# First-kind feed-forward: the gate half by Strassen as well, the sums' low parts made by GpSimd from two sum buffers; mixer 2's last probabilities scaled by VectorE

## The chip, the cores and the metric

One Trainium2 chip, of which the program uses one core. The metric is device time in microseconds (us) of one execution, the median of several. Engines are named as in the profile: PE (TensorE's matmuls) and PEld (its weight loads), DVE (VectorE), ACT (ScalarE), POOL (GpSimd), SP (SyncE, which here only issues DMAs). SBUF is the on-chip working memory, PSUM the matmuls' accumulator, in eight banks.

## The reference

Two stacks of two layers each, on 512 tokens of 1024 features in float32. A layer of the first stack is feed-forward, mixer, feed-forward; a layer of the second is mixer, feed-forward with a short convolution. What the change touches is the first stack's feed-forward (four of them: two layers, two each) and the attention in the second stack's mixer:

```python
def swiglu(x, w_gate, w_up, w_down):          # 1024 -> 2816 -> 1024
    return (jax.nn.silu(x @ w_gate) * (x @ w_up)) @ w_down
...
f = swiglu(rmsnorm(x, ffn1_pre_g[l]), ffn1_w_gate[l], ffn1_w_up[l], ffn1_w_down[l])
x = x + FFN_RESIDUAL_WEIGHT * rmsnorm(f, ffn1_post_g[l])
...
# forgetting_attention, the second stack's mixer, one block of queries
s = jnp.where(mask, s, NEG_INF_2)
p = jax.nn.softmax(s, axis=-1)
return jnp.einsum("bhqk,bkhd->bqhd", p.astype(v.dtype), v[:, :end])
```

## The kernel before

Float32 products are made of three matmuls. Each operand is split into a high part (rounded to the matmul's own format, by ACT: a copy) and a low part (what the rounding left, by DVE: a subtraction), and a product is high x high, high x low and low x high. Weights stream from memory in pieces of 512 KB: SP loads one into `raw[0]` or `raw[1]`, ACT makes `whi`, DVE makes `wlo` (`split_hi`, `split_lo`, L638 and L645), and PE reads both. In the mixers POOL makes the low parts of most pieces, with the same instruction (`pool_mix1`, `pool_mix2`).

**A feed-forward of the first kind** (`pe_ffn`, `act_ffn`, `dve_ffn`) makes its 2816 hidden columns in eleven iterations of 256. An iteration `i` has four granules `q` of one piece each: 0 and 1 are the two halves (in depth) of the gate's columns, 2 and 3 those of up's. Granules of even `q` use buffer 0, of odd `q` buffer 1. PE handles a plain granule with 24 matmuls of 512 columns (`pe_up_granule`, L657 to L659). From iteration `FIRST` = 2 to `LAST` = 10 the up granules are done by Strassen's scheme in Winograd's form (`pe_strassen`, L708 to L710): two depth pairs with seven products each instead of eight, each product three matmuls, so 42 matmuls of 256 columns. It needs:

- sums of the activations, `tsum`, `thi`, `tlo`, made once per feed-forward (`t_sums`, `t_lo`, `t_hi`: four instructions each). Every Strassen granule waits for all four `t_lo`.
- sums of the piece's weight blocks, made for each granule by DVE in three dependent additions into the one buffer `wsum` (L1387, L1390, L1392: "the three sums" below), then split: `sumhi` by ACT (L1165), `sumlo` by DVE (L1397). `sumlo[1]` is the tensor `wlo[2]`. Three of the piece's four blocks are split themselves (768 of 1024 columns: L1177 on ACT, L1394 on DVE).
- the combination of the four PSUM banks into the result: ACT copies one corner out (`corner`, L1185), DVE adds four times, each time a PSUM operand to an SBUF operand (`combine`, L1417 to L1423).

Each engine runs its own instructions in the order in which they are written; semaphores tie the engines together. In an iteration of the loop DVE has, in this order: the three sums, split and `sumlo` of granule 3; the gate's scaling from PSUM (L1494); the splits of the next iteration's two gate granules (L645); the combination (`up`); sums, split and `sumlo` of the next granule 2; the product silu(gate) x up (`hidden`, L1507). ACT has the high parts, silu (L1204) and the corner. POOL has nothing in this loop. SP loads a buffer again when the split of the piece two granules earlier is done (`load_raw` waits for `weights_split`); ACT may overwrite `whi` and `sumhi` of a buffer when PE has finished the granule two earlier.

**Mixer 2** goes through twenty units of two heads by one query block. After a unit's exponentials (ACT, L2457) DVE inverts the two row sums (L2718) and ACT scales the probabilities (`norm`, L2447), before PE transposes them (L2294, L2296).

Of the kernel before, what the change touches and what calls it, by code (L numbers as in the profile page):

```python
# [328 lines left out]
def program(nc, I, out):  # L329
    with ExitStack() as ctx:  # L330
# [814 lines left out]
        def act_ffn(act, b, g, f):  # L1145
# [34 lines left out]
            def corner(i):  # L1180


                act.wait_ge(b.s.granules_done, gb + 4 * i + 4 + CR)
                act.wait_ge(b.s.hidden_free, f.ev(l) + 2 * i + 1 + CR)
                act.activation(S[0][:, SEQ // 2:SEQ], ps[:, 4, 0:SEQ // 2], ACT.Copy).then_inc(b.s.corner_out, 1)  # L1185
# [1914 lines left out]
```

## Time and profile before

| | us |
|---|---|
| median of 3 runs | 3313.84 (3313.59 to 3314.48) |
| the profiled execution: its time | 3314.5 |
| the profiled execution: its span | 3312.5 |
| PE busy | 3273.5 (99%) |
| DVE busy | 2000.5 (60%) |
| ACT busy | 1499.0 (45%) |
| POOL busy | 295.4 (9%) |

The profiled execution agrees with the median to 0.7 us. Times of rows count from the start of the span. A busy share over the whole span mixes ten stages, so the rows below are read from the stage that the change edits; the third of the four feed-forwards is taken as the example, whose loop over iterations 2 to 10 lies between 1052.51 and 1241.57 us. An instruction's duration in a row runs from its start to its end, and that includes time in which it stands started but held back.

### The profile page before, as it was taken

Reading aid. Unit: us, or ns where it says so; the run is one execution under the profiler, and the core shown is the slowest. Engines: PE = TensorE matmul, PEld = TensorE weight load, DVE = VectorE, ACT = ScalarE, POOL = GpSimd, SP = SyncE. Lnnn points to the kernel's source line nnn. Section 1 sums busy time; section 2 is a strip of 40 time slices with the busy share of each in tenths; the row PEclk is TensorE's granted clock in tenths of the full one; section 3 lists DMA queues with packets and bytes.
Section 4 is the critical chain, followed back from the end, with each engine's and each line's share of the span. In section 5 each row is a group of like instructions: output and inputs, shape, how many; then the busy total and the mean of one; then the engine's idle time right before and its main releaser. Section 6 shows DMA issues by size and latency. Waiting matters only on the chain.

```text
span 3312.5 us, 56195 instructions
## 1 busy us (share of the span) xinstructions
PE 3273.5 (99%) x22486; PEld 2942.4 (89%) x22486; DVE 2000.5 (60%) x2730; ACT 1499.0 (45%) x2560; POOL 295.4 (9%) x161
## 2 busy tenths in 40 slices
PE   8999999999999999999999999999999999999998
PEld 7888977889889998877888889889999998899998
DVE  6664556666627673656676627747664377476643
ACT  5333446543435333546543425565433355754432
POOL 1000122100010000122100002210000022100000
PEclk9999999999999999999999999999999999999999
DMA  4334321233332332311233332112232321222232
GB/s 121 101 99 133 106 58 58 71 97 100 98 104 84 101 98 94 107 58 58 71 101 97 99 104 70 52 61 77 89 95 88 104 65 49 71 77 89 89 94 85
DMA packets 330743, 287.56 MB, mean 87 GB/s; under 512 B 9697, under 2 KB 326201, under 8 KB 330581
## 3 DMA queue, kind: packets, MB, share of 16 engines
q1 hardware_dynamic: 328569, 281.02, 28.4%
q10 hardware_dynamic: 2012, 4.24, 0.3%
q8 instruction: 118, 1.93, 0.2%
q14 instruction: 44, 0.36, 0.0%
HBM read 283.10 MB, written 5.27 MB: 87 GB/s over the span
## 4 chain that ended last, share of the span: by engine, by line
PE 91%; DVE 4%; ACT 3%; DMA 1%; issue 1%; SPq 0%; ACTq 0%; DVEq 0%
PE ps L657 19%; PE ps L658 18%; PE ps L659 18%; PE ps L710 7%; PE ps L708 7%; PE ps L709 7%; PE ps L763 2%; PE ps L2206 2%; PE ps L2208 2%; PE ps L2207 2%; PE ps L767 1%; PE ps L1773 1%; PE ps L1817 1%; PE ps L1801 1%; DVE m_scan L2040 1%
## 5 line engine op out<-in xcount | busy, mean ns | idle before, releaser
L645 DVE TENSOR_TENSOR wlo<-raw,whi 128x1024 fp32r<-128x1024 f32 x340 | 407.1, 1197 | 788.0 <-ACT whi L638 785.1
L657 PE MATMUL ps<-xhi,whi 128*128 128x512 f32 (+2 forms) x2512 | 837.0, 333 | 0.0
L658 PE MATMUL ps<-xlo,whi 128*128 128x512 f32 (+2 forms) x2512 | 827.8, 330 | 0.0
L659 PE MATMUL ps<-xhi,wlo 128*128 128x512 f32 (+2 forms) x2512 | 825.0, 328 | 0.0
L638 ACT ACTIVATE whi<-raw 128x1024 fp32r<-128x1024 f32 (+1 forms) x421 | 434.7, 1035 | 658.7 <-PE ps L659 559.8
L657 PEld LDWEIGHTS ps<-xhi,whi 128*128 128x128 f32 x2512 | 473.0, 188 | 61.4 <-issue 19.2
L659 PEld LDWEIGHTS ps<-xhi,wlo 128*128 128x128 f32 x2512 | 472.5, 188 | 44.8
L658 PEld LDWEIGHTS ps<-xlo,whi 128*128 128x128 f32 x2512 | 473.4, 188 | 40.2 <-issue 0.5
L657 PE MATMUL ps<-hhi,whi 128*128 128x512 f32 (+2 forms) x1056 | 358.8, 340 | 0.0
L658 PE MATMUL ps<-hlo,whi 128*128 128x512 f32 (+2 forms) x1056 | 358.1, 339 | 0.0
L659 PE MATMUL ps<-hhi,wlo 128*128 128x512 f32 (+2 forms) x1056 | 357.8, 339 | 0.0
L846 POOL TENSOR_TENSOR S<-S 128x512 f32<-128x512 f32 (+5 forms) x58 | 79.5, 1371 | 2201.2 <-ACT S L877 2150.5
L645 POOL TENSOR_TENSOR wlo<-raw,whi 128x1024 fp32r<-128x1024 f32 (+1 forms) x81 | 204.5, 2525 | 721.4 <-ACT whi L638 721.4
L657 PEld LDWEIGHTS ps<-hhi,whi 128*128 128x128 f32 x1056 | 198.9, 188 | 24.5 <-issue 1.4
L659 PEld LDWEIGHTS ps<-hhi,wlo 128*128 128x128 f32 x1056 | 198.5, 188 | 24.4
L658 PEld LDWEIGHTS ps<-hlo,whi 128*128 128x128 f32 x1056 | 198.9, 188 | 22.7
L1177 ACT ACTIVATE whi<-raw 128x768 fp32r<-128x768 f32 x72 | 61.1, 848 | 255.2 <-PE ps L659 255.2
L710 PE MATMUL ps<-xhi,wlo 128*128 128x256 f32 (+2 forms) x584 | 163.7, 280 | 0.0
L2206 PE MATMUL ps<-xhi,whi 128*128 128x264 f32 x480 | 143.8, 300 | 1.9 <-DVE m_vt L2606 1.1
L708 PE MATMUL ps<-xhi,whi 128*128 128x256 f32 (+2 forms) x512 | 145.1, 283 | 0.0
L709 PE MATMUL ps<-xlo,whi 128*128 128x256 f32 (+2 forms) x512 | 142.8, 279 | 0.0
L1472 DVE SCALAR_TENSOR_TENSOR S<-S,par 128x528 f32<-128x528 f32 (+1 forms) x176 | 126.3, 759 | 23.1 <-ACT S L1157 17.2
(327 smaller groups left out, 6938.5 us busy)
## 6 DMA issues: line engine op xcount, KB each, us to landing
raw<-in_ffn_w_up_dram SPq DMA_DIRECT2D x176, 512.0 KB, 3.7
raw<-in_ffn_w_down_dram SPq DMA_DIRECT2D x120, 512.0 KB, 3.4
raw<-in_w_in_dram SPq DMA_DIRECT2D x94, 512.0 KB, 3.8
raw<-in_ffn_w_gate_dram SPq DMA_DIRECT2D x88, 512.0 KB, 3.7
raw<-in_w_out_dram SPq DMA_DIRECT2D x32, 512.0 KB, 3.5
raw<-in_ffn_w_down_dram SPq DMA_DIRECT2D x24, 256.0 KB, 2.7
tbias_scratch<-rev_scratch ACTq DMA_DIRECT2D x1, 3072.0 KB
y<-tbias_scratch SPq DMA_DIRECT2D x6, 512.0 KB, 4.6
```

Of the source, the lines that this page charges most:

```text
L638: act.activation(into[:, 0:n], raw[slot][:, 0:n], ACT.Copy).then_inc(b.s.weights_hi, 1)
L645: eng.tensor_tensor(lo[:, 0:n], raw[slot][:, 0:n], hi[:, 0:n].bitcast(F32), ALU.subtract).then_inc(b.s.weights_split, 1)
L657: pe.matmul(o, wh, hi[:, t0:t0 + w], start=first, stop=False)
L658: pe.matmul(o, wh, lo[:, t0:t0 + w], start=False, stop=False)
L659: ins = pe.matmul(o, wl, hi[:, t0:t0 + w], start=False, stop=last)
L708: pe.matmul(o, wh, hi, start=first, stop=False)
L709: pe.matmul(o, wh, lo, start=False, stop=False)
L710: return pe.matmul(o, wl, hi, start=False, stop=last)
L763: pe.matmul(view(bank, h), wt[n][:, wcol:wcol + P], xhi[:, c, t0:t0 + w], start=(start and wt is whi), stop=False)
L846: pool.tensor_tensor(dst, dst, src, ALU.add).then_inc(e.y_summed, 1)
L1472: ins = dve.scalar_tensor_tensor(out=c_, in0=S[o][:, k:k + b.T], scalar=tap(l, k, 2 * i + o, up), in1=c_, op0=ALU.mult, op1=ALU.add)
L2206: pe.matmul(o, wh, xhi[:, t, t0:t0 + w], start=(t == 0), stop=False)
```

## The change

In the four feed-forwards of the first kind, iterations 2 to 10:

- the gate granules (q 0 and 1) are done by Strassen like the up granules: PE calls `pe_strassen` for all four; `STRASSEN_GRAN`, the number of Strassen granules of a feed-forward, goes from 18 to 36;
- each granule's `sumlo` is made by POOL in a loop of its own (`pool_ffn`), not by DVE;
- there are two sum buffers (`wsums[q % 2]`), so that a granule's sums can be made before the `sumlo` of the granule before it is done;
- DVE combines the gate as well (`gate_combined`), then scales it from SBUF (`gate_scaled`); one operand of its sign is turned, which silu's scale undoes;
- the order of DVE's and ACT's instructions in the loop is written anew: ACT makes `sumhi` ahead of the block split, and each granule's sums follow the block split of the granule before;
- before the loop, the first Strassen granule is now granule (2, 0), two granules earlier than it was.

In mixer 2 the units 16 to 19 have their probabilities scaled by DVE (`normed`), right behind the inverse, and ACT no longer scales them.

```diff
@@ PE
                 with pe.Fori(0, ROUNDS + 1) as j:
-                    for q in range(2):
-                        pe_up_granule(pe, b, l, f, FIRST + j, q)
-                    for q in (2, 3):
-                        pe_strassen(pe, b, l, f, FIRST + j, q, 2 * j + q - 1)
+                    for q in range(4):
+                        pe_strassen(pe, b, l, f, FIRST + j, q, 4 * j + q + 1)
@@ POOL
+        def pool_ffn(pool, b, f, l):
+            n = f.hb(l) // KF
+            with pool.Fori(0, ROUNDS + 1) as j:
+                for q in range(4):
+                    pool.wait_ge(b.s.sums_hi, STRASSEN_GRAN * n + 4 * j + q + 1)
+                    pool.tensor_tensor(sumlo[q % 2][:, :], wsums[q % 2][:, :], sumhi[q % 2][:, :].bitcast(F32),
+                                       ALU.subtract).then_inc(b.s.sums_split, 1)
...
             for l in range(LAYERS):
+                pool_ffn(pool, b1, f1, l)
                 pool_y(pool, b1, l * 3)
                 pool_mix1(pool, l)
                 pool_y(pool, b1, l * 3 + 1)
+                pool_ffn(pool, b1, f2, l)
                 pool_y(pool, b1, l * 3 + 2)
@@ ACT
             def blocks_hi(i, q, count):
+                act.wait_ge(b.s.granules_done, gb + 4 * i + q + 1)
+                sums_hi(count, q)
                 act.wait_ge(b.s.weights_landed[q % 2], 16 * (f.gb2(l) + 2 * i + q // 2) + 16)
-                act.wait_ge(b.s.granules_done, gb + 4 * i + q + 1)
                 act.activation(blocks(whi[q % 2]), blocks(raw[q % 2]), ACT.Copy).then_inc(b.s.weights_hi, 1)
-                sums_hi(count, q)
...
                 with act.Fori(0, ROUNDS) as j:
                     i = FIRST + j
-                    blocks_hi(i, 3, 2 * j + 2)
-                    silu(i)
-                    hi_split(i + 1, 0)
-                    corner(i)
-                    hi_split(i + 1, 1)
-                    blocks_hi(i + 1, 2, 2 * j + 3)
+                    corner(i, 0)
+                    blocks_hi(i, 3, 4 * j + 4)
+                    blocks_hi(i + 1, 0, 4 * j + 5)
+                    silu(i, True)
+                    corner(i, 1)
+                    blocks_hi(i + 1, 1, 4 * j + 6)
+                    blocks_hi(i + 1, 2, 4 * j + 7)
@@ DVE: sums() is the old sums_split() without the split and sumlo; blocks_lo() is the split
                 dve.wait_ge(b.s.weights_landed[q % 2], 16 * (f.gb2(l) + 2 * i + q // 2) + 16)
-                dve.wait_ge(b.s.sums_split, STRASSEN_GRAN * n + count - 1)
+                if not isinstance(count, int) or STRASSEN_GRAN * n + count > 2:
+                    dve.wait_ge(b.s.sums_split, STRASSEN_GRAN * n + count - 2)
...
                 dve.wait_ge(b.s.weights_hi, gb + 4 * i + q + 1)
                 dve.tensor_tensor(blocks(wlo[q % 2]), blocks(raw[q % 2]), blocks(whi[q % 2]).bitcast(F32),
                                   ALU.subtract).then_inc(b.s.weights_split, 1)
-                dve.wait_ge(b.s.sums_hi, STRASSEN_GRAN * n + count)
-                dve.tensor_tensor(sumlo[q % 2][:, :], wsum[:, :], sumhi[q % 2][:, :].bitcast(F32),
-                                  ALU.subtract).then_inc(b.s.sums_split, 1)
...
             with dve.Fori(0, ROUNDS) as j:
-                sums_split(i, 3, 2 * j + 2)
-                dve.wait_ge(b.s.hidden_done, f.hb(l) + 2 * i)
-                gate(i)
-                lo_split(i + 1, 0)
-                lo_split(i + 1, 1)
-                up(i, j + 1)
-                sums_split(i + 1, 2, 2 * j + 3)
+                gate_combined(i, 2 * j + 1)
+                blocks_lo(i, 3)
+                sums(i + 1, 0, 4 * j + 5)
+                gate_scaled()
+                blocks_lo(i + 1, 0)
+                sums(i + 1, 1, 4 * j + 6)
+                up(i, 2 * j + 2)
+                blocks_lo(i + 1, 1)
+                sums(i + 1, 2, 4 * j + 7)
                 hidden(i)
+                blocks_lo(i + 1, 2)
+                sums(i + 1, 3, 4 * j + 8)
@@ DVE, mixer 2
+            def normed(u):
+                n = unit2(u)[4]
+                dve.wait_ge(s.inv_done, U + u + 1)
+                for h in range(2):
+                    w = m2.w[u % 3][:, h, 0:n]
+                    ins = dve.tensor_scalar(w, w, m2.inv[u % 3][:, h:h + 1], None, ALU.mult)
+                ins.then_inc(s.probs_done, 1)
```

**DVE in the loop.** Before, from the sums of the next iteration's granule 2 to the end of the loop's body (`wsum` are the sums, `wlo<-raw,whi` is the block split, `sumlo<-wsum,sumhi` the sums' low part, `hf` the product):

```order
L1387 TENSOR_TENSOR wsum<-raw 128x2x256
L326 REGISTER_ALU
L1390 TENSOR_TENSOR wsum<-wsum,raw 128x2x128
L326 REGISTER_ALU
L1392 TENSOR_TENSOR wsum<-wsum,raw 128x2x128
L1393 REGISTER_ALU
L1394 TENSOR_TENSOR wlo<-raw,whi 128x2x384
L1396 REGISTER_ALU
L1397 TENSOR_TENSOR sumlo<-wsum,sumhi 128x1024
L1507 ISA
L1507 TENSOR_TENSOR hf<-S 128x2x512
```

Now, on the same engine, from the sums of the next iteration's granule 2 to the first of the sums of its granule 3 (the numbers of lines are the changed kernel's; `wlo<-raw,whi` is granule 2's block split):

```order
L1403 TENSOR_TENSOR wsum<-raw 128x2x256
L327 REGISTER_ALU
L1406 TENSOR_TENSOR wsum<-wsum,raw 128x2x128
L327 REGISTER_ALU
L1408 TENSOR_TENSOR wsum<-wsum,raw 128x2x128
L1534 REGISTER_ALU
L1535 ISA
L1535 TENSOR_TENSOR hf<-S 128x2x512
L1412 REGISTER_ALU
L1413 TENSOR_TENSOR wlo<-raw,whi 128x2x384
L1402 REGISTER_ALU
L1403 TENSOR_TENSOR wsum<-raw 128x2x256
```

`sumlo` has left the engine, other work (here the product, elsewhere the gate's scaling or a combination) stands between a granule's sums and its split, and the next granule's sums follow the split.

**POOL.** Before, from its last set-up instructions on through the first feed-forward's output sums (`S`) to the splits of mixer 1:

```order
L2821 MEMSET dist 64x64
L2822 MEMSET negc 128x128
L2825 AFFINE_SELECT negc<-negc 128x128
L846 TENSOR_TENSOR S<-S 128x512 x5
L846 TENSOR_TENSOR S<-S,ye 128x512
L645 TENSOR_TENSOR wlo<-raw,whi 128x1024 x20
```

Now, from the same set-up instructions (the tensor `wlo` of the second and fourth subtraction is `sumlo[1]`):

```order
L2872 MEMSET dist 64x64
L2873 MEMSET negc 128x128
L2876 AFFINE_SELECT negc<-negc 128x128
L853 UNCONDITIONAL_BRANCH
L853 ISA
L856 TENSOR_TENSOR sumlo<-wsum,sumhi 128x1024
L855 REGISTER_ALU
L856 TENSOR_TENSOR wlo<-wsum,sumhi 128x1024
L855 REGISTER_ALU
L856 TENSOR_TENSOR sumlo<-wsum,sumhi 128x1024
L855 REGISTER_ALU
L856 TENSOR_TENSOR wlo<-wsum,sumhi 128x1024
```

The loop of 36 subtractions stands behind the set-up, whose first row waits for ACT's constants (`act_constants`).

**DVE ahead of the loop.** Before, from the gate of iteration 1 to the first sums:

```order
L1494 TENSOR_TENSOR S<-ps,r 128x2x512
L1445 TENSOR_TENSOR tsum<-hf 128x1024
L1446 TENSOR_TENSOR tsum<-hf 128x1024
L1448 SCALAR_TENSOR_TENSOR tsum<-tsum,hf 128x1024
L1451 SCALAR_TENSOR_TENSOR tsum<-tsum,hf 128x1024
L645 TENSOR_TENSOR wlo<-raw,whi 128x1024
L1457 TENSOR_TENSOR tlo<-tsum,thi 128x1024 x4
L645 TENSOR_TENSOR wlo<-raw,whi 128x1024
L1521 TENSOR_TENSOR hf<-ps,S 128x512 x2
L1387 TENSOR_TENSOR wsum<-raw 128x2x256
```

Now, from the same gate to the second granule's sums:

```order
L1510 TENSOR_TENSOR S<-ps,r 128x2x512
L1403 TENSOR_TENSOR wsum<-raw 128x2x256
L1406 TENSOR_TENSOR wsum<-wsum,raw 128x2x128
L1408 TENSOR_TENSOR wsum<-wsum,raw 128x2x128
L1461 TENSOR_TENSOR tsum<-hf 128x1024
L1462 TENSOR_TENSOR tsum<-hf 128x1024
L1464 SCALAR_TENSOR_TENSOR tsum<-tsum,hf 128x1024
L1467 SCALAR_TENSOR_TENSOR tsum<-tsum,hf 128x1024
L1413 TENSOR_TENSOR wlo<-raw,whi 128x2x384
L1473 TENSOR_TENSOR tlo<-tsum,thi 128x1024 x4
L1403 TENSOR_TENSOR wsum<-raw 128x2x256
```

The first granule's sums stand ahead of the activations' sums, and the split of that granule ahead of the four `tlo`.

## Rows read from the trace of the kernel before

**Rows 1.** The page: each engine's busy time, share of the span, instructions.

```profile
PE 3273.5 (99%) x22486; PEld 2942.4 (89%) x22486; DVE 2000.5 (60%) x2730; ACT 1499.0 (45%) x2560; POOL 295.4 (9%) x161
```

**Rows 2.** Stretches: length; PE, PEld, DVE, ACT, POOL busy (instructions); granted clock, DMA share, GB/s.

```profile
1052.51:1063.63 11.12, 11.12 (x49) 9.02 (x48) 10.46 (x14) 2.97 (x3) 0.00 (x0) 1.00 0.43 126
1063.63:1073.52 9.89, 9.89 (x86) 9.88 (x85) 4.76 (x5) 3.90 (x5) 0.00 (x0) 1.00 0.29 81
1052.51:1241.57 189.06, 189.06 (x1190) 170.09 (x1188) 133.18 (x168) 68.12 (x86) 0.00 (x0) 1.00 0.35 100
```

**Rows 3.** Timeline of DVE and ACT in the loop: start, duration, engine, line, tiles.

```profile
1076.42 0.69 DVE L1417 TENSOR_TENSOR S<-ps,S 128x512 f32<-128x512 f32 x1
...
1078.47 0.42 DVE L1423 TENSOR_TENSOR S<-ps,S 128x256 f32<-128x256 f32 x1
1079.22 0.69 DVE L1387 TENSOR_TENSOR wsum<-raw 128x512 f32<-128x512 f32 x1 [0.34 <-DVE S L1423]
...
1080.41 0.43 DVE L1392 TENSOR_TENSOR wsum<-wsum,raw 128x256 f32<-128x256 f32 x1
1080.75 0.95 DVE L1394 TENSOR_TENSOR wlo<-raw,whi 128x768 fp32r<-128x768 f32 x1
...
1083.11 1.22 DVE L1507 TENSOR_TENSOR hf<-S 128x1024 f32 x1
1084.24 0.69 DVE L1387 TENSOR_TENSOR wsum<-raw 128x512 f32<-128x512 f32 x1
...
1080.87 1.06 ACT L1165 ACTIVATE sumhi<-wsum 128x1024 fp32r<-128x1024 f32 x1 [0.74 <-DVE wsum L1392]
```

**Rows 4.** Groups by shape, ACT, 1052.51 to 1241.57: busy us, mean ns, idle before.

```profile
L1177 ACT ACTIVATE whi<-raw 128x768 fp32r<-128x768 f32 x17 | 14.4, 848 | 60.1 <-PE ps L659 60.1
```

**Rows 5.** Timeline of POOL and DVE in the mixers and an output stage, where both work.

```profile
446.22 2.41 POOL L645 TENSOR_TENSOR wlo<-raw,whi 128x1024 fp32r<-128x1024 f32 x1 [5.31 <-ACT whi L638]
...
446.47 0.42 DVE L2063 TENSOR_TENSOR m_w<-ps,y 128x256 f32<-128x256 f32 x1
...
541.22 2.39 POOL L645 TENSOR_TENSOR wlo<-raw,whi 128x1024 fp32r<-128x1024 f32 x1 [7.32 <-ACT whi L638]
...
542.15 1.74 DVE L2037 TENSOR_TENSOR m_w<-m_w,later 128x256 f32<-128x256 f32 x1 [1.43 <-ACT m_w L1928]
...
1619.07 0.74 POOL L846 TENSOR_TENSOR S<-S 128x256 f32<-128x256 f32 x1
...
1619.46 1.44 DVE L645 TENSOR_TENSOR wlo<-raw,whi 128x1024 fp32r<-128x1024 f32 x1 [1.06 <-ACT whi L638]
...
2118.48 2.83 POOL L645 TENSOR_TENSOR wlo<-raw,whi 128x1024 fp32r<-128x1024 f32 x1 [8.21 <-ACT whi L638]
...
2117.63 1.44 DVE L2655 SCALAR_TENSOR_TENSOR m_aconv<-m_apad,par,m_aconv 128x528 f32<-128x528 f32 x2
```

**Rows 6.** Timeline of DVE and POOL ahead of the loop, third and first feed-forward.

```profile
1043.89 1.22 DVE L1494 TENSOR_TENSOR S<-ps,r 128x1024 f32<-128x1024 f32 x1
...
1051.06 4.62 DVE L1457 TENSOR_TENSOR tlo<-tsum,thi 128x1024 fp32r<-128x1024 f32 x4
...
1056.74 1.28 DVE L1521 TENSOR_TENSOR hf<-ps,S 128x512 f32<-128x512 f32 x2
...
67.15 0.63 ACT L2938 ACTIVATE dist<-dist 128x512 f32<-128x512 f32 x1
...
68.27 1.01 POOL L2825 TENSOR_SCALAR_AFFINE_SELECT negc<-negc 128x128 f32<-128x128 f32 x1
```

**Rows 7.** Mixer 2's last units: the stretch, and the scaling on ACT there.

```profile
2176.00:2222.00 46.00, 41.90 (x318) 35.65 (x318) 22.47 (x33) 37.79 (x74) 6.59 (x3) 1.00 0.22 68
...
L2447 ACT ACTIVATE m_w<-m_w,m_inv 128x528 f32<-128x528 f32 x2 | 1.5, 782 | 0.0
```

**Rows 8.** Loads in the third loop (KB, us to landing), and a stretch at the end.

```profile
raw<-in_ffn_w_up_dram SPq DMA_DIRECT2D x15, 512.0 KB, 3.7
...
3308.00:3312.00 4.00, 1.37 (x7) 0.96 (x5) 1.08 (x2) 0.60 (x1) 0.00 (x0) 0.50 0.53 197
```

More of the change, by code:

```diff
@@ L147 @@
 ROUNDS = LAST - FIRST
-STRASSEN_GRAN = 2 * ROUNDS + 2
-COMBINED = ROUNDS + 1
+STRASSEN_GRAN = 4 * ROUNDS + 4
+COMBINED = 2 * ROUNDS + 2
 EARLY = UP_ITERS - 1
@@ L215 @@
 OUT_STEP = {21: (2, 3)}
+LAST_PAIR = 3 * QB + 1
 FILL2 = [13, 13, 13, 13, 12] * 3 + [11, 11, 10]
@@ L462, in program @@
         xg = hf[:, 4:4 + KD, 0:SEQ]
+        area = ExitStack()
+        skip = ab("sums_skip", [P, 2 * TM])
+        wsums = [ab("wsum2", [P, 1024]), wsum]
+        area.close()
         area = ExitStack()
@@ L1164, in sums_hi @@
                 act.wait_ge(b.s.sums_made, STRASSEN_GRAN * n + count)
-                act.activation(sumhi[q % 2][:, :], wsum[:, :], ACT.Copy).then_inc(b.s.sums_hi, 1)
+                act.activation(sumhi[q % 2][:, :], wsums[q % 2][:, :], ACT.Copy).then_inc(b.s.sums_hi, 1)
             def hidden_hi(k):
@@ L1173, in blocks_hi, with corner @@
             def blocks_hi(i, q, count):
+                act.wait_ge(b.s.granules_done, gb + 4 * i + q + 1)
+                sums_hi(count, q)
                 act.wait_ge(b.s.weights_landed[q % 2], 16 * (f.gb2(l) + 2 * i + q // 2) + 16)
-                act.wait_ge(b.s.granules_done, gb + 4 * i + q + 1)
                 act.activation(blocks(whi[q % 2]), blocks(raw[q % 2]), ACT.Copy).then_inc(b.s.weights_hi, 1)
-                sums_hi(count, q)
[L1180 to L1185, printed above, removed]
+            def corner(i, up):
+                act.wait_ge(b.s.granules_done, gb + 4 * i + 2 * up + 2 + CR)
+                act.wait_ge(b.s.hidden_free, f.ev(l) + 2 * i + up + CR)
+                act.activation(S[0][:, SEQ // 2:SEQ], ps[:, 4 * up, 0:SEQ // 2], ACT.Copy).then_inc(b.s.corner_out, 1)
             def x_scaled():
@@ L1197, in t_hi, with silu @@
                     act.activation(thi[:, j, :, :], tsum[:, j, :, :], ACT.Copy).then_inc(b.s.t_hi, 1)
-            def silu(i):
+            def silu(i, negative=False):
                 if b.conv:
@@ L1203, in silu @@
                     act.wait_ge(b.s.gate_in, f.hb(l) + 2 * i + o + 1)
-                    act.activation(S[2 + o][:, 0:b.T], S[2 + o][:, 0:b.T], ACT.Silu).then_inc(b.s.silu_done, 1)
+                    act.activation(S[2 + o][:, 0:b.T], S[2 + o][:, 0:b.T], ACT.Silu,
+                                   scale=-1.0 if negative and o == 0 else 1.0).then_inc(b.s.silu_done, 1)
             def hidden(i):
@@ L1497, in gate, with gate_combined, gate_scaled @@
                 dve.sem_inc(b.s.hidden_free, 1)
+            def gate_combined(i, combined):
+                dve.wait_ge(b.s.granules_done, gb + 4 * i + 2 + CR)
+                dve.wait_ge(b.s.hidden_done, f.hb(l) + 2 * i)
+                combine(combined, 0)
+                dve.sem_inc(b.s.hidden_free, 1)
+            def gate_scaled():
+                two = SS[:, 2:4, 0:SEQ]
+                dve.tensor_tensor(two, two, r[:, 0:SEQ].unsqueeze(1).to_broadcast([P, 2, SEQ]),
+                                  ALU.mult).then_inc(b.s.gate_in, 2)
             def up(i, combined):
                 dve.wait_ge(b.s.granules_done, gb + 4 * i + 4 + CR)
-                combine(combined)
+                combine(combined, 1)
                 dve.sem_inc(b.s.hidden_free, 1)
@@ L1570, in dve_ffn @@
             gate(1)
+            sums(FIRST, 0, 1)
             t_sums()
-            lo_split(2, 0)
+            blocks_lo(FIRST, 0)
             t_lo()
-            lo_split(2, 1)
+            sums(FIRST, 1, 2)
+            blocks_lo(FIRST, 1)
             plain_up(1)
-            sums_split(FIRST, 2, 1)
+            sums(FIRST, 2, 3)
+            blocks_lo(FIRST, 2)
+            sums(FIRST, 3, 4)
             if g == 0:
                 dve_constants(dve, ch)
-            per = 2 * 2 + 4
+            per = 4 * 2 + 2 * 4
             with dve.Fori(0, ROUNDS) as j:
@@ L2515, in act_mix2 @@
                     inverse(st.sums[0])
-                if 0 < n_step <= UNITS2:
+                if 0 < n_step <= LAST_PAIR:
                     norm(n_step - 1)
@@ L2723, in dve_mix2 @@
                 for g, hf in st.halves:
+                    if n_step == UNITS2 - 1 and hf == 1:
+                        inverted(n_step)
+                        normed(n_step)
                     evac_half(g, hf)
```

38 lines of the change are left out of this document (22 added, 16 removed).

## The prediction

> **What bounds the kernel now.** I read the page first: PE is busy 99% of the span, DVE 60%, POOL 9% [rows 1]. Then a table of stretches of one feed-forward's loop, because the shares mix stages: over its nine iterations (189.06 us) PE never idles at granted clock 1.00, DVE is busy 133.18, POOL not at all [rows 2]. One iteration's two plain granules take 11.12 us (5.56 each), its two Strassen granules 9.89 (4.94 each), 21.01 together or 5.25 per granule [rows 2]. So PE's work is the bound there, and taking 0.62 off each of two granules in nine iterations of four feed-forwards would give back 44.7 us, if PE stayed the bound. What decides is whether the others can feed PE a Strassen granule every 4.94 us, and for that I read the timeline of DVE and ACT in the loop, and then places elsewhere in which POOL and DVE work at the same time.
>
> **What POOL and DVE do to each other** [rows 5]. POOL's subtraction of 128x1024 takes 2.39 us alone. At 541.22 it ran to 543.61; a DVE instruction with both operands in SBUF started at 542.15 and is shown with 1.74 us. An addition of the same size takes 0.43 [rows 3]; here it ended 0.28 behind POOL. At 1619.46 DVE's own 128x1024 split started beside a POOL addition that ended at 1619.81: it took 1.44 and ended 1.09 behind, where it takes 1.22 or 1.23 alone (four of them take 4.62 in a row, rows 6). The other way round, POOL's subtraction at 2118.48 found a DVE instruction under way until 2119.07 and ended 2.24 behind that, shown with 2.83. So whichever comes second is held to the other's end and then takes its own time less some 0.14. A DVE instruction that reads PSUM and SBUF is not held: 0.42 at 446.47, inside POOL's 446.22 to 448.63.
>
> The Trainium skill, SBUF — State Buffer, section Who interferes with whom, says that a VectorE instruction with two SBUF inputs contends with a GpSimd instruction that reads SBUF, that the shared ports are an exclusive lock taken by whoever issues first, and that the other fully blocks. The rows agree on who is held and differ on the 0.14 that the held one saves; what the page's reading gives is the fourth rival.
>
> **The loop after the change, per granule.** DVE's order is: sums of granule g, something else, block split of g, sums of g+1. The steps from one set of sums to the next:
> - the three sums: 1.62 (1079.22 to 1080.84 [rows 3]);
> - `sumhi` on ACT starts 0.03 later (1080.87) and takes 1.06 [rows 3];
> - POOL then asks, about 0.08 after ACT, and takes 2.39 [rows 5];
> - the block split. ACT makes its high part (0.85 [rows 4]) only behind `sumhi`, so DVE can ask 1.9 after the sums, POOL already at 1.18. POOL is always first, and the split, 0.95 alone [rows 3], ends 0.81 behind POOL;
> - the next sums begin 0.08 before the split's end, as in rows 3 (0.69 from 1084.24, against a product that ends at 1084.33).
>
> Sum: 1.62 + 0.03 + 1.06 + 0.08 + 2.39 + 0.81 − 0.08 = **5.90 us** per granule. PE's matmuls take 4.94, so PE would wait 0.96 for each block split. What stands between sums and split is covered: the gate's scaling and the product take 1.22 each and start before POOL asks; a combination takes 2.05 in before (1076.42 to 1078.47) and 0.42 more for its last piece, 2.47 in all [rows 3], reads PSUM, and fits into the 3.56 us between the sums' end and POOL's. If that cover were gone (combinations held too) see the second rival. The loads are no limit: 3.7 us to land [rows 8], issued when the split two granules earlier is done, a wait of 11.8. ACT's work per granule (1.06 + 0.85, a corner or a silu) leaves it idle. Moving `sumhi` ahead of the block copy costs the copy nothing that counts, since the split waits for POOL anyway.
>
> From the first loop iteration's fourth granule to the last there are 32 steps per feed-forward: 32 × (5.90 − 5.25) = 20.8 us, **83 us** in four.
>
> **Ahead of the loop.** Before, granule (2,0) starts on PE at 1052.51 and (2,3) at 1063.63 + 4.94 = 1068.57 [rows 2]. The gate of iteration 1 ends at 1045.11; `t_sums` and one split fill the time until 1051.06 [rows 6], so `t_sums` takes 5.95 − 1.22 = 4.73. After: sums of (2,0) to 1046.6, `t_sums` to 1051.3, POOL's part of (2,0) to about 1053.4, its split to 1054.3, and only then the four `tlo`, 4.62 [rows 6], to 1058.9. A plain (2,0) needed none of them; a Strassen one does, so PE starts 6.4 late. Then sums of (2,1) to 1060.4, the rest of its chain to 1064.9; the product of iteration 1, 1.28 [rows 6], comes next, so (2,2) follows 7.3 later and (2,3) 5.9 after that, at about 1078.1: **9.6 us** late. In the first feed-forward POOL's set-up (1.01 us behind ACT's scaling at 67.15 [rows 6]) precedes its loop and now waits until ACT has done granule (2,1): from the last `tlo` that is 1.5 + 1.06 + 0.85 + 0.63 + 1.01 + 2.39 and some waits, about 8, until (2,0) can start; then three granules follow at 4.94 instead of 5.9, 7.3 and 5.9, which recovers 4.3. I take 3.6 more there. Sum: 4 × 9.6 + 3.6 = **42 us**. At the other end of the loop nothing new is late: the first down piece's split is ready when PE asks.
>
> **Mixer 2.** PE idles 46.00 − 41.90 = 4.1 us over the last units, per layer, and ACT is the busiest of the others with 37.79; its two scalings there take 0.78 each [rows 7]. Giving four units' scalings to DVE (22.47 busy) gains between nothing and the 4.1; if DVE's two land behind a POOL subtraction they lose up to 2.2. I take −1.5 a layer, **−3 us** in two.
>
> **Sum.** 3314.5 + 83 + 42 − 3 = 3436.5 for the profiled execution; that lies 0.7 above the median, so **3436 us**, 3.7% slower.
>
> One more effect has only distant bounds: PE's waits. In the stretches shown where PE idles a tenth the granted clock is 1.00 [rows 7]; at the very end, with PE busy a third, it is 0.50, which is the 1.2 GHz level [rows 8]. Opening stalls of 6 to 14 us may drop it once per feed-forward: 0 to 8 us in all; I take nothing.
>
> **The rivals.**
> 1. *No hold in this loop* (the other side). If DVE's splits run beside POOL at their own length, DVE's chain is some 4.4 us and PE stays the bound at 4.94. The wait for `tlo` remains, about 4.6 us at (2,3), and 32 × 0.31 = 9.9 comes back: −5.3 per feed-forward, −21; with +4 for the first and −3 in mixer 2, **3294**. It decides if the split ends less than 3.4 us behind its sums' end (4.94 − 1.62 + 0.08) instead of 4.4. Against it: three overlaps in rows 5, each held.
> 2. *Combinations held as well.* In two of four granules POOL, asking at 1.18, would stop the combination for 2.39, and the split would come behind it: sums, 2.47, 2.39 and 0.95 in a row, about 6.9 with their overlaps, 0.98 over 5.90; 128 × 0.49 = 63 more, **3500**. Against it: the 0.42 at 446.47 [rows 5].
> 3. *The two engines share in pieces.* Then only the demand counts: 1.62 + 0.95 + 2.39 + half of 1.22 = 5.57 a granule, 0.32 × 128 = 41, with openings some 30 in place of 42: **3383**. Against it: the held ones end a whole own length, less 0.14, behind the holder.
> 4. *The held split saves nothing.* Then it ends 0.95 behind POOL and each granule takes 6.04: 128 × 0.14 = 18 more, **3455**. Against it: the three overlaps in rows 5, all of them 0.14 short. This is how the Trainium skill's page named above has it.
>
> That the change does not do what it says can be set aside: POOL's 144 subtractions and PE's 42 matmuls in each granule are in the order.
>
> **How the numbers follow.** Forecast 0.76; held split saves nothing 0.08; no hold 0.07; combinations held 0.04; shared in pieces 0.05. The forecast's own spread: 0.12 us a granule either way (hand-overs of 0.03 to 0.08, the saved 0.14) is ±15; openings ±12; mixer 2 −5 to +7; clock 0 to +8. So 3400 to 3475, which takes in the fourth rival and leaves out the other three (0.16) and some 4 in 100 of the forecast itself. A measurement of this kernel can tell about 0.2% (6.6 us) from no change. Faster 0.07 is the first rival; same 0.02, a mixture of it with the third; slower 0.91.
>
> **What would show it.** In the changed kernel's loop: POOL's subtractions at 2.4 us, 144 of them; DVE's block split shown with about 1.9 to 2.5 us instead of 0.95, each ending 0.8 behind POOL; PE waiting about 1 us per granule for that split; nine iterations in about 219 us instead of 189; a first wait of PE of over 6 us for `tlo`. Wrong, if splits show 0.95 (first rival), combinations grow to over 3 us (second), or POOL's subtractions stretch (third).

## The result

The changed kernel takes 3441.56 us (median of 4 runs, 3440.78 to 3442.98) against 3314.16 for the kernel before in the same comparison: 1.038 times as long, 95% interval 1.0368 to 1.0393. The prediction was 3436 with a range of 3400 to 3475. The profiled execution has a span of 3439.1 us, 126.5 above that of before.

### The profile after

The page's first line answers [rows 1]: engine, busy us, share of the span, instructions.

```profile
PE 3273.6 (95%) x23782; PEld 2993.1 (87%) x23782; DVE 2260.6 (66%) x3034; ACT 1555.7 (45%) x2652; POOL 640.9 (19%) x305
```

PE's busy time is the same to 0.1 us although its work fell by 44.7. A matmul of this shape is shown with 0.28 us where the next one starts 0.12 behind it, so each wait of PE shows some 0.16 of a tail as busy, and there are 135 waits for the block split alone. In the 32 steps below PE is shown busy for 5.20 us per granule (166.52 / 32), where the work is 4.94; over 128 such steps that makes 34 us, and the rest of the 44.7 is not taken apart here. The busy sum over the span is no measure of PE's work here, and the stretches are read instead. The loop of the third feed-forward, in two stretches as in [rows 2] (length; PE, PEld, DVE, ACT, POOL busy with instructions; granted clock, DMA share, GB/s): the first three Strassen granules, and then the 32 steps from the fourth granule to the last.

```profile
1126.19:1145.81 19.62, 16.73 (x126) 16.33 (x126) 14.86 (x19) 5.77 (x7) 7.16 (x3) 0.92 0.19 55
1145.79:1335.11 189.32, 166.52 (x1344) 160.62 (x1344) 170.15 (x209) 74.33 (x101) 76.92 (x32) 1.00 0.31 89
```

32 granules in 189.32 us are 5.92 us each (5.25 before). PE idles 12% of a stretch in which it never idled, and POOL's 32 subtractions take 2.40 each. Here is one granule with a combination and one with the gate's scaling, on DVE, POOL and ACT (start, duration, engine, line, tiles; the tensor `wlo` in POOL's first row is `sumlo[1]`), the answer to [rows 3]:

```profile
1140.97 0.42 DVE L1408 TENSOR_TENSOR wsum<-wsum,raw 128x256 f32<-128x256 f32 x1
1141.38 0.69 DVE L1433 TENSOR_TENSOR S<-ps,S 128x512 f32<-128x512 f32 x1
...
1143.44 0.41 DVE L1439 TENSOR_TENSOR S<-ps,S 128x256 f32<-128x256 f32 x1
1144.01 1.78 DVE L1413 TENSOR_TENSOR wlo<-raw,whi 128x768 fp32r<-128x768 f32 x1 [0.15 <-DVE S L1439]
1145.70 0.68 DVE L1403 TENSOR_TENSOR wsum<-raw 128x512 f32<-128x512 f32 x1
...
1147.22 1.22 DVE L1524 TENSOR_TENSOR S<-S,r 128x1024 f32<-128x1024 f32 x1
1149.16 2.53 DVE L1413 TENSOR_TENSOR wlo<-raw,whi 128x768 fp32r<-128x768 f32 x1 [0.73 <-ACT whi L1191]
1151.62 0.68 DVE L1403 TENSOR_TENSOR wsum<-raw 128x512 f32<-128x512 f32 x1
...
1142.56 2.40 POOL L856 TENSOR_TENSOR wlo<-wsum,sumhi 128x1024 fp32r<-128x1024 f32 x1 [3.51 <-ACT sumhi L1178]
1148.47 2.40 POOL L856 TENSOR_TENSOR sumlo<-wsum,sumhi 128x1024 fp32r<-128x1024 f32 x1 [3.51 <-ACT sumhi L1178]
...
1141.43 1.06 ACT L1178 ACTIVATE sumhi<-wsum 128x1024 fp32r<-128x1024 f32 x1 [2.98 <-DVE wsum L1408]
1142.39 0.83 ACT L1191 ACTIVATE whi<-raw 128x768 fp32r<-128x768 f32 x1
```

POOL ends at 1144.96 and at 1150.87; the block splits (L1413) end at 1145.79 and 1151.69, 0.83 and 0.82 behind, however early they started. The combination's rows that run beside POOL, up to 1143.85, keep 0.69 and 0.41. The split's group by shape over the 32 steps (busy us, mean ns, idle before):

```profile
L1413 DVE TENSOR_TENSOR wlo<-raw,whi 128x768 fp32r<-128x768 f32 x32 | 67.8, 2118 | 14.6 <-ACT whi L1191 11.6 <-DVE S L1439 2.1
```

And what PE waited for in this feed-forward (us in total, times, longest):

```profile
PE ps L714 <- DVE wlo L1413: 25.7, 34, 2.3
PE ps L714 <- DVE tlo L1473: 6.8, 1, 6.8
```

So the 0.95 us of the split became 2.12 on average, and that split is what PE waits for, after one wait of 6.8 us for the activations' low parts.

Where the 126.5 us lie, from the same marks in both traces (from the gate of iteration 1 to the start of the last Strassen matmul on transformed activations):

| | before | after | difference |
|---|---|---|---|
| first feed-forward | 56.20 to 253.76 | 56.32 to 289.78 | +35.9 |
| second | 684.47 to 882.04 | 720.19 to 949.28 | +31.5 |
| third | 1043.89 to 1241.45 | 1110.88 to 1340.25 | +31.8 |
| fourth | 1671.84 to 1869.40 | 1770.55 to 1999.68 | +31.6 |
| behind the fourth, mixer 2 in it | 1443.1 | 1439.4 | −3.7 |
| stages between them | | | −0.6 |

### The profile page after: what moved, and what is told of

Same layout as the page of the kernel before. It is cut to its first block, busy times and chain, and to the rows that moved or that the text cites. A ratio compares the mean times of both kernels' runs of the same rounds, so it can differ in the third digit from the quotient of the medians.

```text
span 3439.1 us, 60001 instructions
## 1 busy us (share of the span) xinstructions
PE 3273.6 (95%) x23782; PEld 2993.1 (87%) x23782; DVE 2260.6 (66%) x3034; ACT 1555.7 (45%) x2652; POOL 640.9 (19%) x305
## 4 chain that ended last, share of the span: by engine, by line
PE 67%; DVE 16%; issue 11%; ACT 4%; DMA 1%; DVEq 1%; ACTq 0%; POOL 0%; SPq 0%; POOLq 0%
PE ps L663 14%; PE ps L664 14%; PE ps L665 13%; PE ps L714 4%; PE ps L716 4%; PE ps L715 4%; DVE wsum L1403 3%; PE ps L769 2%; ACT whi L1191 2%; DVE wsum L1406 2%; DVE wlo L1413 2%; PE ps L2242 2%; PE ps L2244 1%; PE ps L2243 1%; DVE S L1436 1%
## 5 line engine op out<-in xcount | busy, mean ns | idle before, releaser
L651 DVE TENSOR_TENSOR wlo<-raw,whi 128x1024 fp32r<-128x1024 f32 (+1 forms) x268 | 318.7, 1189 | 599.8 <-ACT whi L644 596.8
L663 PE MATMUL ps<-xhi,whi 128*128 128x264 f32 (+2 forms) x1936 | 610.7, 315 | 0.0
L664 PE MATMUL ps<-xlo,whi 128*128 128x264 f32 (+2 forms) x1936 | 600.0, 310 | 0.0
L665 PE MATMUL ps<-xhi,wlo 128*128 128x264 f32 (+2 forms) x1936 | 598.5, 309 | 0.0
L665 PEld LDWEIGHTS ps<-xhi,wlo 128*128 128x128 f32 x1936 | 364.1, 188 | 20.3
L1413 DVE TENSOR_TENSOR wlo<-raw,whi 128x768 fp32r<-128x768 f32 x144 | 305.0, 2118 | 79.3 <-ACT whi L1191 66.8
L1178 ACT ACTIVATE sumhi<-wsum 128x1024 fp32r<-128x1024 f32 x144 | 152.8, 1061 | 421.7 <-DVE wsum L1408 413.4
L856 POOL TENSOR_TENSOR sumlo<-wsum,sumhi 128x1024 fp32r<-128x1024 f32 x72 | 173.3, 2407 | 411.0 <-ACT sumhi L1178 411.0
L714 PE MATMUL ps<-thi,sumhi 128*128 128x256 f32 x864 | 243.2, 281 | 0.0
L715 PE MATMUL ps<-tlo,sumhi 128*128 128x256 f32 x864 | 243.0, 281 | 0.0
```

Source lines behind the costliest of these rows:

```text
L651: eng.tensor_tensor(lo[:, 0:n], raw[slot][:, 0:n], hi[:, 0:n].bitcast(F32), ALU.subtract).then_inc(b.s.weights_split, 1)
L663: pe.matmul(o, wh, hi[:, t0:t0 + w], start=first, stop=False)
L664: pe.matmul(o, wh, lo[:, t0:t0 + w], start=False, stop=False)
L665: ins = pe.matmul(o, wl, hi[:, t0:t0 + w], start=False, stop=last)
L714: pe.matmul(o, wh, hi, start=first, stop=False)
L715: pe.matmul(o, wh, lo, start=False, stop=False)
```

## Experiments

The theory: POOL's subtraction and a DVE instruction with two SBUF operands exclude each other, so the block split is held to POOL's end, and this hold lies on the chain that feeds PE. Rivals are that POOL's length stands in the chain without any hold, that the Strassen gate is too much for DVE in any case, and that mixer 2's part or the opening explain a different share. A time below that stands without a range is of a single execution; the eleven of the first experiment lie between 3309.21 and 3312.29.

### Mixer 2 alone

Edit: the kernel before, with the change's hunks for mixer 2 and no others (`normed` for units 16 to 19, `norm` of ACT up to `LAST_PAIR`).

> The kernel before with the change's mixer 2 part alone (DVE scales the probabilities of units 16 to 19). Theory: that part stands by itself and gives what the changed kernel's stretch behind the fourth feed-forward shows, 3.7 us less: 3310.4 us, and PE's idle time in the last units of each layer falls from 4.1 to about 2.2 us. Rival: the 3.7 us have another source (something that the longer feed-forwards shift), and this kernel takes 3314.

Measured: 3310.7 us against 3313.8, ratio 0.9991 (0.9982 to 1.0); the span is 3309.0 against 3312.5. The last units of a layer, 46 us of them, as in [rows 7]:

```profile
2176.00:2222.00 46.00, 43.14 (x328) 37.01 (x327) 26.50 (x41) 34.21 (x65) 6.58 (x3) 1.00 0.21 69
```

PE's idle time in this stretch falls from 4.1 to 2.9 us rather than to 2.2, but 43.14 us of work fit where 41.90 did. The interval touches 1.0, though each of the 11 executions lies below each of the 15 of the kernel before (3312.60 to 3316.56). Behind the fourth feed-forward this kernel takes 1439.5 us, as the changed kernel does (1439.4) and not as the kernel before (1443.1). So the part stands by itself as a gain of 3 to 4 us.

### POOL only writes

Edit to the changed kernel's POOL loop:

```diff
-                    pool.tensor_tensor(sumlo[q % 2][:, :], wsums[q % 2][:, :], sumhi[q % 2][:, :].bitcast(F32),
-                                       ALU.subtract).then_inc(b.s.sums_split, 1)
+                    pool.tensor_tensor(sumlo[q % 2][:, 0:8], wsums[q % 2][:, 0:8], sumhi[q % 2][:, 0:8].bitcast(F32),
+                                       ALU.subtract)
+                    pool.memset(wsums[q % 2][:, 8:1024], 0.0)
+                    pool.memset(sumlo[q % 2][:, 8:1024].bitcast(F32), 0.0).then_inc(b.s.sums_split, 1)
```

> The changed kernel, but POOL computes no low parts: it subtracts 8 columns, then only writes (two fills of 1016 columns, about 2 us in all), so the sums' low parts are left out. Theory (POOL's reads of SBUF and DVE's instructions with two SBUF operands exclude each other): writes don't hold DVE, the block split shows 0.95 us instead of 2.1, PE becomes the bound at 4.94 to 5.0 us per granule, and the time falls to 3290 to 3305. Rival (anything that POOL does holds DVE, or the chain is long by POOL's duration alone): split still ends behind POOL, 5.5 to 5.9 us per granule, 3390 to 3440.

Measured: 3303.86 us. A granule's timeline on DVE and POOL (the split's line is 1415 here):

```profile
1147.53 0.96 DVE L1415 TENSOR_TENSOR wlo<-raw,whi 128x768 fp32r<-128x768 f32 x1 [0.72 <-ACT whi L1193]
...
1146.98 0.95 POOL L858 MEMSET wsum<- 128x1016 f32 x1
1147.87 0.95 POOL L859 MEMSET sumlo<- 128x1016 f32 x1
```

The split's group in the third feed-forward, from 1080 to 1230 us:

```profile
L1415 DVE TENSOR_TENSOR wlo<-raw,whi 128x768 fp32r<-128x768 f32 x30 | 28.8, 958 | 13.7 <-ACT whi L1193 10.9 <-DVE S L1441 2.0
```

The split runs wholly inside POOL's fills and takes its own 0.96; PE's only wait in that feed-forward's loop is one of 5.1 us for the activations' low parts. POOL was busy for some 2.0 us of each granule instead of 2.4, and still nothing was held, so its being busy didn't make the hold; what this edit takes away are its reads. That is what the Trainium skill has in SBUF — State Buffer, section Who interferes with whom: a GpSimd instruction that only writes doesn't contend with such a VectorE instruction. The time is 10 us above what the prediction gave for its first rival (3294), had that mechanism been true.

### The split ahead of the other work

Edit: ACT copies the blocks before it makes `sumhi` (and the corner behind it), and DVE splits right behind the sums.

```diff
+                blocks_lo(i, 3)
                 gate_combined(i, 2 * j + 1)
-                blocks_lo(i, 3)
                 sums(i + 1, 0, 4 * j + 5)
+                blocks_lo(i + 1, 0)
                 gate_scaled()
-                blocks_lo(i + 1, 0)
                 sums(i + 1, 1, 4 * j + 6)
...
```

> The changed kernel with ACT copying the blocks ahead of the sums' high part, and DVE splitting the blocks right behind the sums, so that the split asks before POOL does. Theory (an exclusive lock, whose demand adds up): in granules with a combination, which reads PSUM, POOL runs beside it and a granule takes about 5.0 us; in the other two the hold only passes to the next sums, about 5.8 us. Mean 5.4, time about 3375. Rival (the hold is a matter of who asks first, and goes when the split is early): 4.95 in all granules, about 3318. Second rival (POOL's length stands in the chain anyway): 5.9 and 3440 as before this edit.

Measured: 3411.45 us, between theory and second rival. Steps between the ends of successive splits are 5.70 to 5.83 once the loop has settled (from its second iteration on), mean 5.77. A granule with the product, on DVE and POOL:

```profile
1188.97 0.95 DVE L1413 TENSOR_TENSOR wlo<-raw,whi 128x768 fp32r<-128x768 f32 x1
1189.84 1.22 DVE L1535 TENSOR_TENSOR hf<-S 128x1024 f32 x1
1190.97 2.86 DVE L1403 TENSOR_TENSOR wsum<-raw 128x512 f32<-128x512 f32 x1
...
1190.23 3.06 POOL L856 TENSOR_TENSOR sumlo<-wsum,sumhi 128x1024 fp32r<-128x1024 f32 x1 [3.43 <-ACT sumhi L1178]
```

Here the lock shows from both sides. The split has its 0.95 again. POOL asked at 1190.23, was held until the product's end at 1191.06 and ended 2.23 behind it; the next sums were held to POOL's end at 1193.29 and ended 0.54 behind. The hold moved on, as the theory has it, and that granule took 5.8 as forecast; the first rival (4.95) falls. In a granule with a combination nothing was held, yet it took 5.8 and not 5.0: with the corner now behind `sumhi` the combination waited 0.53 us for it, and the sums behind it 0.34 for the combination's last instruction; sums, split, these two waits and 2.47 add up to 5.8. The 0.53 comes of my own edit, the 0.34 the forecast of 5.0 had left out. DVE's serial work with these two waits, without any hold, is nearly as long as the hold's chain.

### The sums' low parts back on DVE

Edit: `sumlo` on DVE, right behind each block split; POOL idle in the loop.

```diff
+                dve.wait_ge(b.s.sums_hi, STRASSEN_GRAN * n + count)
+                dve.tensor_tensor(sumlo[q % 2][:, :], wsums[q % 2][:, :], sumhi[q % 2][:, :].bitcast(F32),
+                                  ALU.subtract).then_inc(b.s.sums_split, 1)
```

> The changed kernel with the sums' low parts back on DVE, right behind each block split; POOL has nothing in the loop. Theory: what the hold costs a granule (2.39 for POOL's subtraction, partly beside other work) is nearly what DVE pays to do it itself (1.14): a granule with gate scaling or product takes 1.54 + 1.95 + 0.87 + 1.14 = 5.5 us, one with a combination 1.54 + 2.47 + 0.34 + 0.87 + 1.14 = 6.3, mean 5.9; time 3430 to 3445, about as the changed kernel. Rival (POOL's help was worth a DVE instruction of 1.14 us in each granule): 7.0 us per granule, about 3585. Second rival (without POOL no hold, so PE is the bound): 4.95, about 3300.

Measured: 3433.16 us; steps of 5.48 in granules with scaling or product and 6.2 to 6.5 in those with a combination, mean 5.9. That is 8 us less than the changed kernel: in this order, help from POOL with a subtraction of 1.14 us per granule is worth nothing, because the hold that comes with it costs as much.

### POOL's help in the kernel before

Edit: the kernel before with only the up granules' `sumlo` moved to POOL, one sum buffer, gate plain.

> The kernel before with one edit: POOL makes the low parts of the up granules' sums (two in an iteration), the gate stays plain. Theory (the hold costs what stands on DVE's chain, and that chain is not the bound here): in the loop DVE's instructions behind the split are held by about 1 to 2 us twice per iteration, DVE's 6.2 us of idle time per iteration take it, and the time stays at 3314 within 4 us. Rival (moving this work to POOL is harmful by itself): two holds of over 1 us in each of 36 iterations appear in the time, 3380 or more.

Measured: 3343.09 us, ratio 1.008 (1.0063 to 1.0097), where I expected no change. DVE and POOL around granule 2's sums:

```profile
1098.04 0.95 DVE L1403 TENSOR_TENSOR wlo<-raw,whi 128x768 fp32r<-128x768 f32 x1
1098.91 1.22 DVE L1513 TENSOR_TENSOR hf<-S 128x1024 f32 x1
1102.41 0.69 DVE L1396 TENSOR_TENSOR wsum<-raw 128x512 f32<-128x512 f32 x1 [2.29 <-POOL sumlo L850]
...
1099.29 3.09 POOL L850 TENSOR_TENSOR sumlo<-wsum,sumhi 128x1024 fp32r<-128x1024 f32 x1 [13.60 <-ACT sumhi L1174]
```

What PE waited for in that loop (us in total, times, longest):

```profile
PE ps L708 <- POOL sumlo L850: 2.6, 8, 0.4
```

DVE has time to spare, as expected (it is busy 94.69 of 174.40 us of the loop); the 2.29 it idles here is itself a wait for POOL's low part, because there is one sum buffer. What I left out is that PE waits for the low part itself: it ends at 1102.38, 4.26 us behind the sums (4.26 = 1102.38 − 1098.12), of which POOL was held some 0.7 by DVE's product. An iteration takes 21.80 us instead of 21.01, and 36 of them 28.4 more; the measured difference is 27.2. The lock has two sides: DVE's slack doesn't protect POOL's result, when PE is waiting for that.

### The opening

Edit: the changed kernel with iteration 2's gate plain, and DVE's order ahead of the loop as in the kernel before (`t_sums`, split, `t_lo`, split, `plain_up`, then the first sums); the loop is unchanged.

> The changed kernel with iteration 2's gate plain, as it was before, and its opening order of DVE with it (the activations' low parts ahead of the first block sums); from iteration 3 on all as in the changed kernel. Theory: the opening's loss (about 10 us in each feed-forward, 14 in the first) is the wait for the activations' low parts and the chain restarted behind them; it shrinks to 1 to 2 us, and the loop keeps its 5.92 us per granule: 3441.6 minus 35 to 40, about 3404. Rival (the opening's loss only moves, since the first chain of granules starts late in any order): 3430 to 3441.

Measured: 3410.12 us, 31 less than the changed kernel (35 to 40 expected); from the first granules the steps are 5.90 to 5.99, and PE waits for nothing but the block splits:

```profile
PE ps L714 <- DVE wlo L1423: 24.4, 34, 1.0
```

The wait for `tlo` is gone and the loss at the opening doesn't come back elsewhere. By the marks of the table above each feed-forward takes 220.9 to 221.0 us, 23.4 over the kernel before. Of these 21.3 are the loop's, so the opening keeps 2.1 in each, the first one included, where 1 to 2 were expected. Together the four feed-forwards give back 37.2 us (130.8 − 93.6), inside the 35 to 40. That the whole kernel gains only 31 has another reason: its first feed-forward begins 4.1 us later (the gate of iteration 1 at 60.41 instead of 56.32), ahead of anything that the edit touches. The same eight microseconds, in this run and in the changed kernel's:

```profile
22.00:30.00 8.00, 8.00 (x43) 7.74 (x43) 7.43 (x17) 5.87 (x12) 0.00 (x0) 0.50 0.25 68
...
22.00:30.00 8.00, 7.67 (x68) 7.32 (x67) 7.22 (x16) 5.55 (x12) 0.00 (x0) 1.00 0.21 66
```

Here PE ran at 0.50, the 1.2 GHz level, behind a wait of 2.6 us that ended at 21.59; in the changed kernel it stayed at 1.00 behind waits of 3.1 there. Why only one of the two fell isn't shown. A single execution of a kernel can so hide 4 us in a place that is not the one under test.

### A mixed kernel

The runs so far say what a better kernel needs: POOL's subtraction beside a combination, which reads PSUM, and nowhere else; DVE's serial work below PE's time; no dependence of the opening on `tlo`. Two granules' work on DVE, with POOL making every second low part, is two times the three sums and a block split, one `sumlo`, one combination and one scaling or product, some 9.4 us against PE's 9.88.

```diff
@@ PE: products that need no sums first, then the wait
+                if late and a == 0:
+                    pe.wait_ge(b.s.sums_split, STRASSEN_GRAN * n + count)
@@ POOL: odd granules
+            with pool.Fori(0, 2 * ROUNDS + 1) as j:
+                pool.wait_ge(b.s.sums_hi, STRASSEN_GRAN * n + 2 * j + 2)
+                pool.wait_ge(b.s.sums_split, STRASSEN_GRAN * n + 2 * j + 1)
+                pool.tensor_tensor(sumlo[1][:, :], wsums[1][:, :], sumhi[1][:, :].bitcast(F32),
+                                   ALU.subtract).then_inc(b.s.sums_split, 1)
@@ DVE: one iteration; low() makes an even granule's low part
+                low(2, c - 1)
+                blocks_lo(i, 3)
+                gate_combined(i, combined - 1)
+                sums(i + 1, 0, c + 1)
+                gate_scaled()
+                sums(i + 1, 1, c + 2)
+                blocks_lo(i + 1, 0)
+                low(0, c + 1)
+                blocks_lo(i + 1, 1)
+                up(i, combined)
+                sums(i + 1, 2, c + 3)
+                hidden(i)
+                sums(i + 1, 3, c + 4)
+                blocks_lo(i + 1, 2)
```

ACT copies the blocks first, then the corner, then `sumhi`; iteration 2's gate is plain, as in the run on the opening.

> Built on the theory: Strassen for the gate from iteration 3 on (iteration 2's gate stays plain, so PE doesn't wait for the activations' low parts), POOL makes the low parts of the odd granules only, beside the combinations, DVE those of the even ones; the block split comes ahead of the combination, sums are made a granule earlier, and PE does the products that need no sums first and waits for the sums' low part only behind them. Lock demand on DVE and POOL is then about 9.4 us for two granules against PE's 9.88. Theory: PE bound, 4.95 to 5.05 us per granule from iteration 3 on, no stall at the opening; 3272 to 3285 us. Rival (holds appear at other places, or the hand-overs make DVE the bound): 5.3 us per granule and 3310 or more.

Measured: **3282.15 us** (3280.29 to 3283.04), ratio 0.9901 to the kernel before (0.9886 to 0.9916): it is 1% faster than the kernel before and 4.6% faster than the changed one. A stretch of the third feed-forward's loop:

```profile
1063.00:1221.00 158.00, 158.00 (x1326) 157.15 (x1326) 148.35 (x221) 73.05 (x99) 38.52 (x16) 1.00 0.33 103
```

And one combination with POOL:

```profile
1142.03 0.96 DVE L1422 TENSOR_TENSOR wlo<-raw,whi 128x768 fp32r<-128x768 f32 x1
1142.91 0.68 DVE L1450 TENSOR_TENSOR S<-ps,S 128x512 f32<-128x512 f32 x1
...
1144.96 0.41 DVE L1456 TENSOR_TENSOR S<-ps,S 128x256 f32<-128x256 f32 x1
1145.71 0.69 DVE L1412 TENSOR_TENSOR wsum<-raw 128x512 f32<-128x512 f32 x1 [0.33 <-DVE S L1456]
...
1143.37 2.42 POOL L856 TENSOR_TENSOR wlo<-wsum,sumhi 128x1024 fp32r<-128x1024 f32 x1 [7.58 <-ACT sumhi L1183]
```

PE is busy 158.00 of 158.00 us again, DVE 148.35: it is 94% full and just fits. POOL's 2.42 us lie between 1143.37 and 1145.79, where DVE only combines. Splits come at 7.85 and 2.1 to 2.3 us in turn, 5.02 us per granule on average.

Two controls change one thing of it each, namely who makes the low parts; what PE's later wait and the new order give by themselves is not taken apart. The first gives all low parts to POOL:

> The mixed kernel with one edit: POOL makes the low parts of all granules, not of the odd ones only. Theory (lock demand adds up, whatever the order): for two granules DVE's own work of 8.3 us, 0.35 for hand-overs at the combination, and one POOL subtraction of 2.4 us that meets no combination, 10.9 to 11.1 us against PE's 9.9, so 5.45 to 5.55 us per granule; 3282 + 128 x 0.5 = 3340 to 3350. Rival (the mixed kernel's order and PE's later wait made the difference, not who computes the low parts): 5.02 us per granule and 3282 again.

Measured: 3370.97 us, 5.70 us per granule (11.4 for two) once the loop has settled. Every second POOL subtraction meets the sums:

```profile
1155.41 0.69 DVE L1412 TENSOR_TENSOR wsum<-raw 128x512 f32<-128x512 f32 x1 [0.75 <-DMA raw<-in_ffn_w_up_dram]
...
1158.80 2.58 DVE L1415 TENSOR_TENSOR wsum<-wsum,raw 128x256 f32<-128x256 f32 x1
...
1158.69 2.41 POOL L856 TENSOR_TENSOR sumlo<-wsum,sumhi 128x1024 fp32r<-128x1024 f32 x1 [3.96 <-ACT sumhi L1183]
```

What DVE waited for in this feed-forward (us in total, times, longest):

```profile
DVE wsum L1412 <- DMA raw<-in_ffn_w_gate_dram: 8.0, 8, 2.0
DVE wsum L1412 <- DMA raw<-in_ffn_w_up_dram: 6.1, 8, 1.1
```

An addition of 0.43 us is shown with 2.58, ending 0.28 behind POOL. The 0.3 to 0.5 us per pair above the expectation have a place that I hadn't counted: the sums wait for the load, 14.1 us in 16 waits in this feed-forward, 0.88 in each pair, where 0.35 for a hand-over had been put. The likely reason, read from the order of the rows and not tested, is that the held DVE splits two granules late and back to back, so that a buffer is free later. The second control gives all low parts to DVE:

> The mixed kernel with one edit: DVE makes the low parts of all granules and POOL has nothing in the loop. Theory: DVE becomes the bound, 9.4 + 1.14 us and about 0.35 for hand-overs, 10.5 to 10.9 us for two granules, 5.25 to 5.45 per granule; 3282 + 128 x 0.3 = 3315 to 3335, no better than the kernel before. Rival (POOL's share is not needed, the order alone made it): 5.02 us and 3282.

Measured: 3345.54 us, 5.48 us per granule, 10 us above the expected range: DVE needs 10.96 for two granules, just over the upper end given (10.9), and I had turned the pair into time with 0.3 us per granule instead of 0.46. DVE is the bound. In this order neither engine alone gets the low parts made in PE's time; both rivals (5.02 without the mix) fall.

## Why the prediction was right

By its own steps:

- **The loop, 83 us.** Measured: 32 × (5.917 − 5.25) = 21.3 per feed-forward, 85. The chain of 5.90 came out as 5.916 to 5.918 in each feed-forward. (The prediction's seven terms add up to 5.91; the slip of 0.01 is 1.3 us in 128 granules.) The split ended 0.81 to 0.83 behind POOL for 0.81, in 141 of 144 granules; POOL took 2.40 for 2.39, and the waits for ACT and POOL were as put. That the combination is not held, on which the second rival hung, rested on one row [rows 5]; each of the 72 combinations now shows it (0.68 to 0.70 and 0.41 to 0.42 per row).
- **The opening, 42 us.** Each feed-forward's difference less 21.3 leaves 10.2 to 10.5 for three of them and 14.6 for the first: 45.6 for 42. In those three the order of events was right (PE's wait for `tlo` is 6.8 us for 6.4 forecast); left out were two waits of 0.21 us before sums that follow a read of PSUM, and other hand-overs. In the first feed-forward the wait for POOL's first low part, behind its set-up, came too (13.0 us), but there the 3.6 more that the prediction took (4.3 measured) are in part luck, since two steps missed in opposite directions. PE starts 13.2 us late (78.15 against 64.83, with marks 0.12 apart) and not 14.4 (6.4 + 8), because POOL, still in its set-up, doesn't hold the first block split. And the three granules behind that take 17.35 us (78.15 to 95.50) and not 3 × 4.94 = 14.82: 1.6 of the difference is the clock, see below, and 0.9 a wait for the split of granule (2,3).
- **Mixer 2, −3 us.** −3.7 in the changed kernel, −3.1 by itself.
- **The rivals.** *No hold*: the trace has 0.82 behind POOL in both kinds of granule, and the run in which POOL only writes shows about what it would be (3304; 3294 forecast). *Combinations held*: 0.69 and 0.41 each. *Shared in pieces*: POOL's 2.40 doesn't stretch. *Held split saves nothing*: it ends 0.82 behind POOL and not 0.95, so the saving (0.13 for 0.14) is there, and the 3455 of that reading is 14 us too high.
- **The clock**, which I had put at 0 to 8 us. Granted clock around the third feed-forward's opening:

```profile
1119.30:1126.20 6.90, 0.38 (x2) 0.00 (x0) 6.90 (x6) 1.57 (x2) 1.53 (x1) 0.74 0.26 76
1126.20:1128.20 2.00, 1.77 (x8) 1.78 (x9) 1.44 (x3) 0.11 (x1) 0.00 (x0) 0.50 0.00 0
1128.20:1132.50 4.30, 4.30 (x34) 4.30 (x34) 2.59 (x2) 1.68 (x2) 2.39 (x1) 0.85 0.01 2
```

After the wait of 6.8 us PE starts at 0.50, the 1.2 GHz level: some thirteen matmuls start 0.21 us apart instead of 0.12, and the rest of the granule is at 1.00 again, the 2.4 GHz level. The 1.3 us lost there cost nothing at the end, since PE has to wait for the third granule's split until 1139.88 (1137.38 + 2.50 on DVE) after two granules either way. In the first feed-forward, behind the wait of 13.0 us, the same is not free:

```profile
78.00:82.00 4.00, 3.85 (x19) 3.86 (x20) 3.62 (x3) 0.00 (x0) 2.34 (x2) 0.56 0.02 4
...
84.90 1.06 ACT L1178 ACTIVATE sumhi<-wsum 128x1024 fp32r<-128x1024 f32 x1 [8.33 <-PE ps L716]
```

Granule (2,0) takes 6.55 us there (78.15 to 84.70), 1.6 over 4.94, and ACT may make `sumhi` of granule (2,2) only when PE has finished (2,0), so the chain of the granules behind it starts 1.6 later. The term that the prediction took as nothing is some 1.6 us.

The sum of 122 us against 126.5 of the span, and 3436 against 3441.6, is off by the opening's 3.6 and the loop's 2 us, less some 1 elsewhere.

## What to carry to other kernels

Before giving an elementwise instruction with SBUF operands to GpSimd, add up what it and VectorE's two-operand instructions take together: in every run here the two ran one after the other, and 2.4 us on GpSimd in place of 1.14 on VectorE makes the sum longer. GpSimd's subtraction was free here only where VectorE meanwhile read PSUM and nobody waited for GpSimd's result (the mixed kernel). When PE's work is shortened on a path where another engine is 70% busy, first work out that engine's chain per unit of PE's work, with its waits, and let the bound change hands on paper.

## What the runs showed of the hardware

- An instruction that was held by the other engine ends 0.13 to 0.17 us short of its own length after the holder: 0.82 for 0.95, 0.28 for 0.43, 0.54 for 0.69, and POOL 2.23 for 2.39.
- POOL gets in between two DVE instructions that stand in a row (asked 1190.23, DVE's product until 1191.06, then POOL before the sums that DVE had queued); it did so in all 64 such granules of that run. The other way round, DVE between two POOL instructions in a row, isn't shown.
- POOL's fills of 128x1016 (0.95 us each) don't hold DVE's block split (0.96 inside them).
